# A decoder step: the samples' dilated keys, transposed and scored four sequences at a time

## What was changed

The 56 steps become 14 (`DIL_STEPS`). A step takes one tile m of four sequences, those with the same par: eight transposes into two banks (banks 0 and 1, or 2 and 3), then the eight products of the step before, in turns over the four groups of 32 partitions. ACT copies one bank (128x512) into the first half of `stage[e % 2]` and DVE the other bank into the second half; `stage` is `kt` and `regr`. DVE's three halvings move into its loop, behind copies 3, 6 and 9. The keys of all eight sequences now have places of their own (`dil_k`), and most are loaded before the steps begin: sequences 4, 0, 2, 6 and 5 before or during the prompt's units 0 to 3, 1 and 3 behind units 10 and 13, and 7 when the prompt's value products are done. Values of sequences 0, 2 and 4 are loaded before the steps, those of 6, 1, 3, 5 when seven of the 14 steps are transposed, and 7 when all are. The gates' weights go round three slots of `w_ring` in place of four, since slot 0 holds keys of sequence 6 from the end of the NSA part on. The loads of `br2`, `br3` and `o1` no longer stand behind the last gate product.

```diff
-W_LOADS += [(f"gate{i}", (i + 2) % W_SLOTS, 1) for i in range(8)]
-W_LOADS += [("br2", 1, 2), ("br3", 3, 2), ("o0", 2, 1), ("o1", 0, 1), ("o2", 1, 1), ("o3", 3, 1)]
+W_LOADS += [(f"gate{i}", (2, 3, 1)[i % 3], 1) for i in range(8)]
+W_LOADS += [("br2", 1, 2), ("br3", 2, 2), ("o0", 3, 1), ("o1", 0, 1), ("o2", 1, 1), ("o3", 2, 1)]
...
-KV_DMAS = [4, 0, 0] * 2 + [1, 1, 2, 2] + [4] * 8 + [2, 2]
+KV_UNITS = 12
+
+KV_DMAS = [4, 0, 0] * 2 + [1, 1, 2, 2] + [2, 2]
+DIL_STEPS = 14
...
-        dil_v = [part(3 * TM_W + N_ZF * TOK, 1792), part(3 * TM_W + N_ZF * TOK + 1792, 1792), spare[:, 0:1792],
-                 ring[:, 2], ring[:, 3], ring[:, 0], part(0, 1792), part(TM_W, 1792)]
-        br_w = [kvring[:, 0], kvring[:, 1], ring[:, 1], ring[:, 3]]
...
+        rows_k, rows_v = in_rows(0, 768, 1792), in_rows(256, 1024, 2048)
+        dil_k = [in_one(low[:, 0:1792]), in_one(kvring[:, 0]), in_one(low[:, 1792:3584]), in_one(kvring[:, 1]),
+                 in_one(spare[:, 0:1792]), rows_k, in_one(ring[:, 0]), rows_v]
+        dil_v = [(spare[:, 1792:2048], [spare[:, 2048:3072]], [low[:, 3584:3840], low[:, 3840:4096]]),
+                 in_one(low[:, 1792:3584]), in_one(ring[:, 1]), in_one(spare[:, 0:1792]), in_one(ring[:, 2]),
+                 in_one(ring[:, 0]), in_one(low[:, 0:1792]), rows_k]
...
+        br_w = [kvring[:, 0], kvring[:, 1], ring[:, 1], ring[:, 2]]
+        stage = (kt[:, :, :].rearrange("p a b -> p (a b)"), regr[:, :, :, :].rearrange("p a b c -> p (a b c)"))
...
                 def gate_unit(i):
                     if i < 2:
                         sp.wait_ge(hid_mm.sem, hid_mm.after(l, 6 + 2 * i))
-                    elif i < 4:
-                        sp.wait_ge(dn_pv.sem, dn_pv.after(l, 5 + i))
+                    elif i == 2:
+                        sp.wait_ge(dn_pv.sem, dn_pv.after(l, 8))
                     else:
-                        sp.wait_ge(gt_mm.sem, gt_mm.after(l, 2 * i - 6))
+                        sp.wait_ge(gt_mm.sem, gt_mm.after(l, 2 * i - 4))
...
-                def load_v(b):
-                    if b < 2:
+                def load_k(b):
+                    if b in (0, 2):
                         sp.wait_ge(hid_mm.sem, hid_mm.after(l, 8))
-                    elif b == 2:
+                    elif b == 4:
                         sp.wait_ge(kst.sem, kst.after(l, 32))
                         sp.sem_inc(sp_steps, 1)
                         sp.wait_ge(rg.sem, rg.after(l, PG_TILES))
-                    elif b < 6:
-                        sp.wait_ge(gt_mm.sem, gt_mm.after(l, 2 * b + 4))
-                    else:
-                        sp.wait_ge(pv_mm.sem, pv_mm.after(l, NU))
-                        sp.sem_inc(sp_steps, 1)
+                    elif b == 6:
+                        sp.wait_ge(dn_pv.sem, dn_pv.after(l, 7))
+                    elif b == 5:
                         sp.wait_ge(tm_out.sem, tm_out.after(l, 16 * 9))
                         sp.sem_inc(sp_steps, 1)
                         sp.wait_ge(kvp_out.sem, kvp_out.after(l, 16))
+                    elif b == 7:
+                        sp.wait_ge(pv_mm.sem, pv_mm.after(l, NU))
+                    else:
+                        sp.wait_ge(biased.sem, biased.after(l, 11 if b == 1 else NU))
+                    sp.sem_inc(sp_steps, 1)
+                    load_dil(b, 0, dil_k[b], dk_rdy[b])
+
+                def load_v(b):
+                    if b == 0:
+                        sp.wait_ge(hid_mm.sem, hid_mm.after(l, 8))
+                    elif b in (2, 4):
+                        sp.wait_ge(gt_mm.sem, gt_mm.after(l, 10 + b))
+                    else:
+                        sp.wait_ge(dkt.sem, dkt.after(l, DIL_STEPS if b == 7 else DIL_STEPS // 2))
                     sp.sem_inc(sp_steps, 1)
                     load_dil(b, 1, dil_v[b], dv_rdy[b])
...
                 gate_unit(0)
-                load_v(2)
+                load_k(4)
                 gate_unit(1)
-                load_v(0)
-                load_v(1)
-                gate_unit(4)
+                load_k(0)
+                load_k(2)
+                gate_unit(3)
                 load_kv(6)
                 load_kv(7)
                 gate_unit(2)
-                gate_unit(3)
+                load_k(6)
+                gate_unit(4)
+                load_k(5)
                 gate_unit(5)
+                load_v(0)
                 gate_unit(6)
                 load_kv(8)
                 gate_unit(7)
                 load_kv(9)
-                load_v(3)
+                load_k(1)
+                load_v(2)
+                load_k(3)
                 load_v(4)
+                load_k(7)
+                for b in (6, 1, 3, 5):
+                    load_v(b)
+                load_v(7)
                 load_kv(10)
-                load_v(5)
                 load_kv(11)
-                load_v(6)
-                load_v(7)
-                for k in range(12, 18):
-                    load_kv(k)
-                load_kv(18)
-                load_kv(19)
-                sp.wait_ge(gt_mm.sem, gt_mm.after(l, 16))
-                sp.sem_inc(sp_steps, 1)
-                load_branches(2, w_rdy[W_SLOT["br2"]])
-                sp.wait_ge(dd_pv.sem, dd_pv.after(l, 3))
-                sp.sem_inc(sp_steps, 1)
-                load_branches(3, w_rdy[W_SLOT["br3"]])
-                for i, (of, n) in enumerate(((dd_pv, 6), (dd_pv, 7), (mg_mm, 3), (mg_mm, 4))):
+                for p in range(2, 4):
+                    sp.wait_ge(dd_pv.sem, dd_pv.after(l, p))
+                    sp.sem_inc(sp_steps, 1)
+                    load_branches(p, w_rdy[W_SLOT[f"br{p}"]])
+                for i, of, n in ((1, dd_pv, 7), (0, gt_mm, 16), (2, mg_mm, 3), (3, mg_mm, 4)):
                     sp.wait_ge(of.sem, of.after(l, n))
                     sp.sem_inc(sp_steps, 1)
                     load(f"o{i}", slot(W_SLOT[f"o{i}"], KC, 256), w_o[ld, :, 256 * i:256 * i + 256].rearrange("o (k p) n -> p (o k) n", p=128))
-                for i, n in enumerate((4, 6, 2, 8)):
+                for i, n in enumerate((4, 6, 8, 2)):
                     sp.wait_ge(wo_mm.sem, wo_mm.after(l, n))
                     sp.sem_inc(sp_steps, 1)
...
-                for e in range(56):
+                for e in range(DIL_STEPS):
                     act.wait_ge(dkt.sem, dkt.after(l, e + 1))
-                    if e >= 4:
-                        act.wait_ge(sd_mm.sem, sd_mm.after(l, e - 3))
-                    A.copy(ktq[:, e % 4], bank(e % 4, 0, 256)).then_inc(dkt_ev.sem, 1)
+                    if e >= 2:
+                        act.wait_ge(sd_mm.sem, sd_mm.after(l, e - 1))
+                    A.copy(stage[e % 2][:, 0:512], bank(2 * (e % 2))).then_inc(dkt_a.sem, 1)
...
-                for a in range(0, 12, 4):
-                    last = halve(a, a + 4)
+                for e in range(DIL_STEPS):
+                    dve.wait_ge(dkt.sem, dkt.after(l, e + 1))
+                    if e >= 2:
+                        dve.wait_ge(sd_mm.sem, sd_mm.after(l, e - 1))
+                    V.tensor_copy(stage[e % 2][:, 512:1024], bank(2 * (e % 2) + 1)).then_inc(dkt_d.sem, 1)
+                    if e in (3, 6, 9):
+                        last = halve(4 * (e // 3) - 4, 4 * (e // 3))
                 last.then_inc(gt_half.sem, 1)
-                dve.wait_ge(sd_mm.sem, sd_mm.after(l, 57))
+                dve.wait_ge(sd_mm.sem, sd_mm.after(l, DIL_STEPS + 1))
...
                 def d_scores(e):
-                    b, m = e // 7, e % 7
+                    par, m = e // 7, e % 7
                     g = 0 if m == 0 else 1 if m < 5 else 2
...
-                    pe.wait_ge(dkt_ev.sem, dkt_ev.after(l, e + 1))
+                    pe.wait_ge(dkt_a.sem, dkt_a.after(l, e + 1))
+                    pe.wait_ge(dkt_d.sem, dkt_d.after(l, e + 1))
                     a = (0, 0, 128)[g] + 128 * (m - (0, 1, 5)[g])
-                    out = bank(5 if g == 1 else 4, a, 128, 32 * pair, 32 * pair + 32)
                     first = par == 0 and m < 2
                     for c in range(2):
-                        last = mm(out, qd[:, pair, g, c, par], ktq[:, e % 4, 128 * c:128 * c + 128], first and c == 0, True, skip_group_check=True)
+                        for pair in range(4):
+                            at = 256 * pair + 128 * c
+                            last = mm(bank(5 if g == 1 else 4, a, 128, 32 * pair, 32 * pair + 32), qd[:, pair, g, c, par],
+                                      stage[e % 2][:, at:at + 128], first and c == 0, True, skip_group_check=True)
                     last.then_inc(sd_mm.sem, 1)
 
-                for e in range(58):
-                    if e < 56:
-                        b, m = e // 7, e % 7
+                for e in range(DIL_STEPS + 1):
+                    if e < DIL_STEPS:
+                        par, m = e // 7, e % 7
                         if m == 0:
-                            pe.wait_ge(kv_rdy[(10 + b) % 2].sem, kv_after(l, 10 + b))
```

(30 more changed lines are left out.)

49 lines of the change are left out of this document (32 added, 17 removed).

## What the kernel has to compute

```python
DIL_CONFIGS = ((128, 1), (512, 4), (2048, 16))   # window, dilation; 4 heads of 64 in each group
def dilated_group(q, kv, q_idx, dil, n_keys, bias):
    offs = dil * jnp.arange(n_keys)
    def block(qb, qi):
        idx = qi[:, None] - offs[None, :]
        kg = kv[:, jnp.maximum(idx, 0)]
        l = jnp.einsum('qbhd,bqnhd->bhqn', qb * scale, kg[:, :, :, 0]) + bias[None, :, None, :]
        p, lse = masked_softmax(l, idx >= 0)
        return jnp.einsum('bhqn,bqnhd->qbhd', p, kg[:, :, :, 1]), lse
# dilated_mixer: the three groups are combined by their softmax denominators
```

## Where the time went without the edit

| what | value |
|---|---|
| median of three runs | 1674.48 us (1672.91 to 1676.75) |
| the profiled execution | 1670.56 us, of which its span 1668.9 us |
| mean granted TensorE clock | 0.975 |
| PE busy, share of the span | 92% |
| DVE, ACT, POOL busy | 19%, 20%, 9% |
| moved by DMA | 288.42 MB, mean 173 GB/s |
| the 56 steps of layer 0 | 438.85 to 492.57 us |
| the 56 steps of layer 1 | 1244.24 to 1298.13 us |

### Profiler output for the unedited kernel

How to read it: one execution, slowest core, us unless ns; L and a number is a source line. 1 busy time by engine, 2 the same in 40 slices (tenths; PEclk the granted TensorE clock), 3 DMA queues, 4 the chain that set the end, 5 groups by cost and what they waited for, 6 DMA issues and landing times.

```text
span 1668.9 us, 24558 instructions
## 1 busy us (share of the span) xinstructions
PE 1542.1 (92%) x8234; PEld 1141.9 (68%) x8234; DVE 314.6 (19%) x797; ACT 327.7 (20%) x853; POOL 156.6 (9%) x256
## 2 busy tenths in 40 slices
PE   6999879989899899999989988798999998999996
PEld 5677465767666677777757756476765676777774
DVE  1111222234202211100021131304430122110001
ACT  0201424134330110100020131322433102110002
POOL 1000323300000100000201023240000010000000
PEclk9999989999999999999999999899999999999998
DMA  8843716665645455556664453547565454655551
GB/s 226 251 136 101 203 52 171 185 203 190 205 127 186 154 200 191 186 176 234 219 182 147 126 136 118 148 133 235 172 198 166 135 199 151 211 202 183 194 209 69
DMA packets 212477, 288.42 MB, mean 173 GB/s; under 512 B 13973, under 2 KB 201575, under 8 KB 211047
## 3 DMA queue, kind: packets, MB, share of 16 engines
q1 hardware_dynamic: 194774, 190.47, 37.3%
q10 hardware_dynamic: 7538, 71.31, 11.3%
q0 software_dynamic: 10048, 25.19, 5.7%
HBM read 277.03 MB, written 72.49 MB: 209 GB/s over the span
## 4 chain that ended last, share of the span: by engine, by line
PE 83%; DMA 5%; DVE 4%; issue 3%; ACT 2%; SPq 2%; POOLq 0%; POOL 0%; DVEq 0%; ACTq 0%
PE psum L1418 76%; PE psum L1422 6%; DMA pages<-in_cache_nsa_kv 3%; DMA block_no<-const_block_no 1%; SPq L501 1%; DMA kv_ring<-in_cache_dil_w 0%; DVE arena L1391 0%; ACT regrouped L825 0%; POOLq L689 0%; DVE pt L1299 0%; ACT xT L1041 0%; SPq L498 0%; SPq L430 0%; SPq L497 0%; SPq L457 0%
## 5 line engine op out<-in xcount | busy, mean ns | idle before, releaser
L1418 PE MATMUL psum<-arena,w_ring 128*128 128x288 f32 (+2 forms) x2816 | 679.0, 404 | 12.6 <-ACT arena L1041 9.3
L1418 PEld LDWEIGHTS psum<-arena,w_ring 128*128 128x128 f32 x2816 | 535.9, 191 | 157.1 <-issue 17.7
L1418 PE MATMUL psum<-xT,w_ring 128*128 128x288 f32 x1408 | 359.5, 410 | 0.0
L1418 PEld LDWEIGHTS psum<-xT,w_ring 128*128 128x128 f32 x1408 | 262.1, 191 | 74.9 <-issue 7.9
L1034 ACT ACTIVATE arena<-arena 128x576 f32<-128x576 f32 x16 | 10.7, 683 | 370.4 <-DVE arena L1389 370.4
L1400 DVE TENSOR_TENSOR arena<-arena 128x288 f32 x64 | 29.3, 458 | 223.6 <-ACT arena L1051 223.6
L1051 ACT ACTIVATE arena<-psum 128x288 f32<-128x288 f32 x64 | 26.3, 411 | 220.8 <-PE psum L1418 220.8
L1418 PE MATMUL psum<-kt,qd 128*32 128x128 f32 x448 | 69.2, 278 | 0.1
L1418 PE MATMUL psum<-arena 64*128 64x128 f32 (+6 forms) x310 | 55.6, 378 | 12.3 <-DMA arena<-const_oh_pcmp 9.9
L703 POOL DMA_DIRECT2D pages<-in_cache_nsa_kv x64 | 38.3, 598 | 301.8 <-ACT regrouped L825 182.6
L1422 PE MATMUL psum<-ident,kv_ring 128*128 128x128 f32 x288 | 58.7, 297 | 5.9 <-DMA kv_ring<-in_cache_dil_w 5.9
(11 more groups left out here) (219 smaller groups left out, 1139.4 us busy)
## 6 DMA issues: line engine op xcount, KB each, us to landing
w_ring<-in_w_ff SPq DMA_DIRECT2D x64, 1024.0 KB, 5.3
w_ring<-in_w_in SPq DMA_DIRECT2D x44, 1024.0 KB, 6.1
out<-in_cache_dil_w ACTq DMA_DIRECT2D x8, 1984.0 KB
pages<-in_cache_nsa_kv POOLq DMA_DIRECT2D x64, 192.0 KB, 4.2
pages<-in_cache_nsa_kv SPq DMA_DIRECT2D x64, 192.0 KB, 4.6
kv_ring<-in_cache_dil_w SPq DMA_DIRECT2D x16, 512.0 KB, 3.7
w_ring<-in_w_o SPq DMA_DIRECT2D x8, 1024.0 KB, 8.3
out<-in_cache_nsa_win ACTq DMA_DIRECT2D x8, 992.0 KB
```

The lines of the kernel that those rows point to most:

```text
L1418: return T.matmul(out, w, x, start=start, stop=stop, **kw)
```

## Forecast, written ahead of the run

PE's own pace was taken to bound the steps; 22.6 us a layer in place of 53.72 and 53.89 saves 62.4 us, giving 1608 or, by the median, 1612; forecast the middle, 1610 us, range 1602 to 1625.

## Measured

Faster: a run takes 3.9% less time than it did.

The changed kernel takes 1610.75 us, the median of four runs (1607.25 to 1611.74), against 1674.46 beside it: a ratio of 0.9606, 95% interval 0.9591 to 0.9621. The forecast was 1610. Its profiled execution took 1611.74 us (span 1610.1), the slowest of the four.

A forecast was written before the change was run, and what follows sets the result against it.

The forecast's parts named there:

- The bound: In the 56 dilated steps PE's own pace, 0.92 us a step, sets the time; PE busy 92% of the span.
- The sum: A layer's steps: 0.90 + 20.9 + 0.82 = 22.6 us, a new step 1.61 us, 62.4 us saved in both layers.
- Going over and back: PE changing between transposes and products in each step: 0.15 us over, 0.12 us back, 0.27 us together.
- the last wait: At the end of a layer's steps the last products wait 0.38 us for copies and so cost 0.82 us.
- the list up to the last products but one: PE's work in a layer: one step of transposes, 0.90 us, then 13 times transposes and products, 20.9 us.
- The step that was wrong: Key products in turns over four groups overlap as the NSA value products do: 0.109 us for four instructions.
- The copies and halvings: ACT's and DVE's bank copies stay covered with 0.8 us to spare, save at the end; DVE's halvings cost zero.
- The loads: Re-dated loads cause no waits: keys 3.8 us to spare, sequence 7's values 9 us, gate weights in three slots zero.
- Rival B: Values late: five loads at 179 GB/s arrive 2 us late, 2 to 4 us a layer, 1614 to 1618 us; chance 5%.
- rival E: Clock falls in the steps and stays down behind them: slower than before, 8 us a layer lost, 1689 us; chance 3%.
- The clock: Transposes 56% of a step; by the skill's rule the clock would fall, by the profile row it stays 1.00.

The follow-up runs named there:

- twin with turns: Changed kernel with three steps together: 24 transposes, then three steps' products in turns over the groups, last step's products behind the new keys; 1605.43 us.
- twelve in a row: Version with three steps together, each batch of products gone through group by group, up to twelve instructions of one group together; 1629.91 us.

## Looking back

### Why the prediction was right, point by point

*The bound.* PE's pace was the bound and still is. The experiment with the loads alone shows that these, which take away all waits for keys, leave the step at 0.92 us.

*The sum.* A layer was forecast at 22.6 us and took 22.61 in both; a step at 1.61 and took 1.60. Going over and back, 0.27 us, was confirmed where it was doubled (0.28, beside 0.10 for a copy); what PE does in that time no run shows. By these figures, an estimate, of the 31.1 us that a layer gained some 3 are waits for keys, some 11 are 42 goings over fewer, and the remaining 17 are the overlap of the groups.

Two terms of the sum were off and cancelled, which is luck. The forecast counts the last wait, 0.38 us, from when the products before had been issued; in the same terms it was 0.60, from 461.07 and four rounds of 0.109 to 462.11, because the row's 0.39 counts only from when the last of them was written. The copy began 0.13 us after the last transpose was written, where 0.03 were put, and the products 0.15 after the copy (461.27 + 0.69 to 462.11), where 0.06 were put, for which there was no row. On the other side the list up to the last products but one was 0.25 us shorter than forecast (439.93 to 461.51, 21.58 in place of 21.83): steps 0.01 shorter, and one going back of 0.12 that the order doesn't have.

*The step that was wrong* is the reason taken for the overlap: that products in turns over four groups give it, by the earlier trace rows. Groups in a row gave 1612.24 us. What those rows showed was products of several groups with no transposes between; the kernel before had the four instructions of one group between transposes, which have the whole array's weights (128*128 in the rows), and no other group's work to run beside them. Its own trace had the exception, where the steps end: behind the last transposes twelve product instructions of the last group stand in a row, then the new keys of the first group:

```profile
491.66 1.17 PE L1418 MATMUL psum<-kt,qd 128*32 128x128 f32 x9
492.57 0.28 PE L1418 MATMUL psum<-arena,qd 128*32 128x32 f32 x3
492.67 0.27 PE L1418 MATMUL psum<-kt,qd 128*32 128x128 f32 x1
```

The new keys start when nine of the twelve have, and run beside the last ones, without turns. How far apart groups may stand was then shown: four instructions of a group in a row overlap wholly, of twelve only the last four overlap with the next group's first, and that kernel was 24.5 us slower than its twin with turns by the medians, 21.2 by the profiled executions (2.4 of them idle time before six batches, as in its first row). The number came out because the change also puts the groups next to one another, and that is luck as far as the turns go: for the same change with groups in a row the theory forecast 1638 to 1646 us, and the time was the same as with turns.

*The copies and halvings* were covered, as forecast. The spare was larger than the prediction used: one engine's copies alone were covered too.

*The loads.* No wait for keys or values, as forecast, with 7 us to spare for sequence 7's values against 9. Rival B's mechanism is real and has a price that the prediction left out: in the experiment with late values it came to waits of 3 to 4 us a layer and a lower clock behind them, the mechanism of rival E.

*The clock.* Transposes became over half of a step's pace (0.87 of 1.60 us), and the granted clock stayed at 1.00, its level of 2.4 GHz, in both stretches. By the rule of the Trainium skill (TensorE: Matmul & The Clock Gate, Part 4: PE-mode transpose), as the prediction applied it to a mix of transposes and products, it would have fallen; the trace does not agree with that. Behind the steps it fell in the value products of the experiment with late values, behind a PE that had waited 3.1 and 3.9 us.

### What to carry to other kernels

Where small products that use 32 columns of the array alternate with work that uses all of it, gather the products of different column groups between two such pieces of work: a layer's 112 transposes and 224 product instructions went from 51 to 22.6 us once eight transposes and sixteen product instructions stood together. Within a batch the order mattered here only where a group had more than about four instructions in a row; taking turns was nowhere slower. Count what covers the copies anew whenever a batch is cut: eight transposes covered a copy that four did not.

### What the runs showed of the hardware that was not expected

TensorE starts matmuls out of the program's order, across column groups. In the rows of twelve in a row, the `pt` instruction at 446.99 is the thirteenth of the program, and three `kt` ones that stand ahead of it start later, from 447.10 on. The rows of before, at 492.57, have the same. All the runs agree with in-order handing out to four groups, each of which takes in about four instructions: four in a row, full overlap; twelve, the next group starts with the ninth; 24 new keys, 0.032 us apart, the next group with the twenty-first (in the change's trace 20 start from 462.54 to 463.14, one by one, then seven from 463.17 to 463.27). The Trainium skill (TensorE: Matmul & The Clock Gate, Part 3: Packing small matmuls) says that matmuls start and end strictly in order; the rows differ from it for products of different groups. Whether the four is a fixed depth, or depends on the shape, was not tried.

New keys of 32 columns, 96 instructions, took 2.83 us with 24 in a row and 1.30 in turns, 0.0135 us for one, where PE did not stop in their midst; so in turns they gained a factor of 2.2, where products of 128 columns gain nearly four (0.109 us for a round of four, 0.107 to 0.109 for one alone).
